# Small parameter loads moved to other queues and doubled, and one PSUM copy moved behind a gate pair, in a transformer-like block with an SSM and a mixture of experts

## The diff under test

SyncE's eight small loads go to ScalarE's queue and become fourteen: lam_re, lam_im and the four B and C parts are each loaded twice, the second time with the halves in the other place, so that B_sw and the swapped C come by DMA and by two more transposes. The two ScalarE copies and four of VectorE's copies go. The six `vrows` loads move from ScalarE's queue to GpSimd's. In the second gate round VectorE copies the first modulation rows after gate pair 2, not before it, and forms `A2_bc` after gate pair 3, not before it. Ahead of the w_out product TensorE waits for the last gate product and for the router's weights at once; before, it did so at tile 4 and at the first router product.

```diff
-        C_rows = work[:, 1024:1280].rearrange("p (b n) -> p b n", b=2)
-        lam_rows = work[0:G, 1536:1664].rearrange("p (s n) -> p s n", s=2)
+        C_rows = work[:, 1024:1536].rearrange("p (s b n) -> p s b n", s=2, b=2)
+        lam_rows = work[0:G, 1536:1792].rearrange("p (s n) -> p s n", s=2)
...
-            load(c_pk, a["c"].rearrange("b (p k) -> p (b k)", p=P), "c_in")
-            for s, name in enumerate(("ssm_lam_re", "ssm_lam_im")):
-                load(lam_rows[:, s, :], a[name].rearrange("l g p -> (l g) p"), "ssm_in")
-            load(t16[:, 0, :], bcast(a["ssm_log_dt"], G), "ssm_in")
-            for half, part in enumerate(("re", "im")):
-                load(C_rows[:, :, ST * half:ST * half + ST],
-                     a["ssm_c_" + part].rearrange("l (b g) h p -> (l g h) b p", b=2), "ssm_in")
-                load(B_st[ST * half:ST * half + ST, :, :], a["ssm_b_" + part].rearrange("l g p h -> p (l g) h"), "ssm_in")
...
+            at = 0
+            for name in ("b_mod", "norm1_g", "norm2_g", "b_in", "pool_scale", "ssm_b_glu"):
+                src = rows128(a[name])
+                gp.dma_start(vrows[at:at + src.shape[0], :], src).then_inc(sem("vrows_in"), 16)
+                at += src.shape[0]
...
-            pe.wait_ge(sem("ssm_in"), 16 * 7)
+            pe.wait_ge(sem("ssm_in"), 16 * 13)
             for s in range(2):
-                tp(ps[0:ST, 2, G * s:G * s + G], lam_rows[:, s, :], ident[0:G, 0:G])
-            for b in range(2):
-                last = tp(ps[:, 1, 128 * b:128 * b + 128], C_rows[:, b, :], ident[:, :])
+                tp(ps[:, 2, G * s:G * s + G], lam_rows[:, s, :], ident[0:G, 0:G])
+            for s in range(2):
+                for b in range(2):
+                    last = tp(ps[:, 1, 256 * s + 128 * b:256 * s + 128 * b + 128], C_rows[:, s, b, :], ident[:, :])
...
-            pe.wait_ge(sem("mul_done"), 4 * KD + 1)
+            pe.wait_ge(sem("mul_done"), 4 * KD + 2)
             pe.wait_ge(sem("mod_rows_done"), 1)
             pe.wait_ge(sem("wout_in"), 16)
+            pe.wait_ge(sem("rw_in"), 32)
             for t in range(J + 2):
                 if t < J:
-                    if t == 4:
-                        pe.wait_ge(sem("mul_done"), 4 * KD + 2)
...
-                    if j == 0:
-                        pe.wait_ge(sem("rw_in"), 32)
...
-            at = 0
-            for name in ("b_mod", "norm1_g", "norm2_g", "b_in", "pool_scale", "ssm_b_glu"):
-                src = rows128(a[name])
-                act.dma_start(vrows[at:at + src.shape[0], :], src).then_inc(sem("vrows_in"), 16)
-                at += src.shape[0]
+            act.dma_start(c_pk, a["c"].rearrange("b (p k) -> p (b k)", p=P)).then_inc(sem("c_in"), 16)
+            for s, name in enumerate(("ssm_lam_re", "ssm_lam_im")):
+                for half in range(2):
+                    act.dma_start(lam_rows[:, s, ST * half:ST * half + ST],
+                                  a[name].rearrange("l g p -> (l g) p")).then_inc(sem("ssm_in"), 16)
+            act.dma_start(t16[:, 0, :], bcast(a["ssm_log_dt"], G)).then_inc(sem("ssm_in"), 16)
+            for s, (first, second) in enumerate((("re", "im"), ("im", "re"))):
+                for half, part in enumerate((first, second)):
+                    act.dma_start(C_rows[:, s, :, ST * half:ST * half + ST],
+                                  a["ssm_c_" + part].rearrange("l (b g) h p -> (l g h) b p", b=2)).then_inc(sem("ssm_in"), 16)
+                    act.dma_start((B_st, B_sw)[s][ST * half:ST * half + ST, :, :],
+                                  a["ssm_b_" + part].rearrange("l g p h -> p (l g) h")).then_inc(sem("ssm_in"), 16)
             act.wait_ge(sem("c_in"), 16)
             fn(csil, c_pk, ACT.Sigmoid).then_inc(sem("csig_done"), 1)
-            act.wait_ge(sem("ssm_in"), 16 * 7)
-            fn(B_sw[0:ST], B_st[ST:P], ACT.Copy).then_inc(sem("b_swapped"), 1)
-            fn(B_sw[ST:P], B_st[0:ST], ACT.Copy).then_inc(sem("b_swapped"), 1)
...
-            for n in (0, ST):
-                v.tensor_copy(LR[n:n + ST], ps[0:ST, 2, 0:G])
-                v.tensor_copy(LI[n:n + ST], ps[0:ST, 2, G:2 * G])
-            v.tensor_copy(work[:, 512:768], ps[:, 1, 0:256])
-            v.tensor_copy(work[0:ST, 768:1024], ps[ST:P, 1, 0:256])
-            v.tensor_copy(work[ST:P, 768:1024], ps[0:ST, 1, 0:256]).then_inc(sem("params_read"), 1)
-            dve.wait_ge(sem("ssm_in"), 16 * 7)
+            v.tensor_copy(LR, ps[:, 2, 0:G])
+            v.tensor_copy(LI, ps[:, 2, G:2 * G])
+            v.tensor_copy(work[:, 512:1024], ps[:, 1, :]).then_inc(sem("params_read"), 1)
+            dve.wait_ge(sem("ssm_in"), 16 * 13)
...
-            dve.wait_ge(sem("b_swapped"), 2)
...
             with dve.Fori(0, 2) as n:
                 gate_pair(n, 1)
+            gate_pair(2, 1)
             dve.wait_ge(sem("mod_mm"), 1)
             v.tensor_copy(work[:, 0:2048], ps[:, 0:4, :].rearrange("p b n -> p (b n)")).then_inc(sem("mod_rows_read"), 1)
-            gate_pair(2, 1)
+            gate_pair(3, 1)
             dve.wait_ge(sem("mod_mm"), 2)
             dve.wait_ge(sem("n2_in"), 16)
             v.scalar_tensor_tensor(A2_bc, ps[:, 0:2, :].rearrange("p b n -> p (b n)"), 1.0, u2t[0], ALU.add, ALU.mult).then_inc(sem("mod_rows_done"), 1)
-            gate_pair(3, 1)
```

## The computation

```python
mod = silu(c) @ w_mod + b_mod                 # six rows of 1024: shift, scale, gate, twice
u   = rms_norm(h, norm1_g) * (1 + scale1) + shift1
u_ssm, u_pool, g_ssm, g_pool = split(u @ w_in + b_in)
a = s5_mixer(u_ssm, lam_re, lam_im, log_dt, b_re, b_im, c_re, c_im, ...)  # 16 groups, 64 states each
b = pool_mixer(u_pool, pool_w, pool_scale)    # causal windows 2, 4, 8, 16
h = h + gate1 * ((sigmoid(g_ssm) * (a @ w_proj_ssm) + sigmoid(g_pool) * (b @ w_proj_pool)) @ w_out)
u2 = rms_norm(h, norm2_g) * (1 + scale2) + shift2
h = h + gate2 * hier_moe(u2)                  # top 1 of 4 groups, then top 2 of 8 experts
out = rms_norm(h, norm_f_g)
```

## The kernel as it stood

| what | value |
|---|---|
| time, median of 3 | 1252.51 us (1250.49 to 1252.89) |
| profiled execution, its own time and span | 1252.89 us, 1251.3 us |
| TensorE busy | 1042.9 us (83%) |
| VectorE, ScalarE busy | 450.0 us (36%), 141.2 us (11%) |
| chain of waits, by engine | PE 71%, DMA 15%, DVE 7% |
| DMA from 5.2 to 38.5 us | 398 GB/s, all 16 engines busy |
| TensorE from 420 to 504 us | 84.00 us busy of 84.00 us, granted clock 1.00 |
| TensorE, L543 in the chain, 470.20 us on | 61.80 us without a gap, x144 |

### Its profile

One profiled execution on the slowest core, in us unless ns is written; L12 is line 12 of the kernel. 1 busy time (PEld: TensorE's weight loads), 2 busy tenths in 40 slices (PEclk: granted clock), 3 DMA queues, 4 the chain that ended last, 5 costly groups with the idle time before them and its releaser, 6 DMA issues.

```text
span 1251.3 us, 23848 instructions
## 1 busy us (share of the span) xinstructions
PE 1042.9 (83%) x9589; PEld 599.6 (48%) x9590; DVE 450.0 (36%) x973; ACT 141.2 (11%) x264; POOL 259.7 (21%) x395
## 2 busy tenths in 40 slices
PE   2899789999999999999955999997999965637930
PEld 0665334445444444455543666675667643424620
DVE  6962524487551212233344222222222211101228
ACT  6313020001110000011120000000000000000003
POOL 1001300040000000000001444443344432212426
PEclk9999889999999999999967999999999998878975
DMA  8700034526221107700071989999999899999646
GB/s 337 254 1 1 0 65 132 154 76 185 83 61 42 42 21 306 290 34 35 34 314 56 394 363 423 423 421 414 424 390 423 367 425 425 427 425 424 261 170 242
DMA packets 80013, 292.93 MB, mean 234 GB/s; under 512 B 13777, under 2 KB 54993, under 8 KB 66013
## 3 DMA queue, kind: packets, MB, share of 16 engines
q1 hardware_dynamic: 70864, 269.23, 54.7%
q0 software_dynamic: 7680, 18.89, 4.0%
q10 hardware_dynamic: 1437, 4.37, 0.9%
HBM read 274.96 MB, written 19.01 MB: 235 GB/s over the span
## 4 chain that ended last, share of the span: by engine, by line
PE 71%; DMA 15%; DVE 7%; issue 2%; SPq 1%; ACT 1%; POOL 1%; POOLq 0%; DVEq 0%; ACTq 0%
PE ps L543 39%; PE ps L772 19%; DMA arena<-in_moe_w_up_dram 12%; PE ps L782 9%; DMA arena<-in_w_mod_dram 2%; DVE arena L1018 2%; DVE work L1208 1%; SPq L281 1%; PE ps L628 1%; DVE work L1018 1%; PE ps L739 1%; PE ps L561 1%; DMA arena<-y_rows 0%; POOL small L526 0%; DVE H L1484 0%
## 5 line engine op out<-in xcount | busy, mean ns | idle before, releaser
L543 PE MATMUL ps<-arena 128*128 128x512 f32 (+3 forms) x1376 | 525.5, 542 | 5.8 <-DVE arena L1018 4.7
L772 PE MATMUL ps<-arena,gate_bc 128*32 128x256 f32 x5120 | 311.1, 397 | 89.0 <-DMA arena<-in_moe_w_up_dram 65.7
L543 PEld LDWEIGHTS ps<-arena 128*128 128x128 f32 x1376 | 253.6, 194 | 267.2 <-issue 262.7
L772 PEld LDWEIGHTS ps<-arena,gate_bc 128*32 128x32 f32 x5120 | 197.3, 115 | 193.2 <-issue 119.8
L1416 DVE STREAM_TRANSPOSE gate_bc<-sg 128x256 f32<-128x256 f32 x80 | 52.6, 657 | 324.4 <-PE ps L772 321.3
L782 PE MATMUL ps<-arena,gate_bc 128*32 128x256 f32 x2560 | 154.5, 379 | 1.0 <-DVE sg L1018 1.0
L782 PEld LDWEIGHTS ps<-arena,gate_bc 128*32 128x32 f32 x2560 | 96.8, 110 | 42.5 <-issue 1.4
L504 POOL DMA_INDIRECT y_rows<-sg,write_now x80 | 81.6, 1020 | 73.6 <-POOL write_now L501 70.0
L496 POOL DMA_INDIRECT sg<-u_rows,read_now x80 | 80.0, 1000 | 63.1 <-POOL read_now L493 63.1
L987 ACT ACTIVATE gate_bc<-ps 128x128 f32<-128x128 f32 x80 | 22.2, 278 | 500.5 <-PE ps L772 500.5
L473 POOL TENSOR_SCALAR small<-small 128x1 f32<-128x1 f32 x8 | 1.5, 192 | 342.9 <-ACT sg L958 342.9
(11 more groups left out here) (239 smaller groups left out, 548.8 us busy)
## 6 DMA issues: line engine op xcount, KB each, us to landing
arena<-in_moe_w_gate_dram SPq DMA_DIRECT2D x32, 2048.0 KB
arena<-in_moe_w_up_dram SPq DMA_DIRECT2D x32, 2048.0 KB
arena<-in_moe_w_down_dram SPq DMA_DIRECT2D x32, 2048.0 KB, 24.1
arena<-in_w_mod_dram SPq DMA_DIRECT2D x32, 512.0 KB, 3.5
arena<-in_w_mod_dram SPq DMA_DIRECT2D x8, 1024.0 KB, 20.4
arena<-in_w_in_dram SPq DMA_DIRECT2D x16, 512.0 KB, 5.1
arena<-y_rows SPq DMA_DIRECT2D x16, 512.0 KB, 9.7
H<-in_x_dram SPq DMA_DIRECT2D x4, 1024.0 KB, 8.0
```

What stands on the lines that cost most here:

```text
L543: last = mm(out, lhsT, rhs, start=(i == 0), stop=(i == len(pairs) - 1))
L772: last = mm(ps[TS * c:TS * c + TS, 0, 0:2 * P], xT[:, k, :], e_gu[s][:, :, k, P * c:P * c + P], start=(k == 0), stop=(k == KD - 1))
```

## Measured

Slower: a run takes 3.4% more time than it did.

The changed kernel took 1297.37 us (median; 1290.55 to 1298.66) against 1252.7 us, a ratio of 1.0337 with a 95% interval of 1.0285 to 1.039: 45 us slower. The forecast was 1273 us, with a range of 1254 to 1291 us, so the direction was right and the size less than half of what was measured.

What follows compares the result with a forecast made beforehand. The prediction put both changed places on the chain that sets the end, with TensorE paced by the w_mod stream at the start. It added 13 us there and 8.5 us in the gate round: 21 us, 1273 us, range 1254 to 1291 us.

Steps and rivals of the forecast that it cites:

- The queues alternate piece by piece: At the start, the DMA engines were expected to alternate between the small loads' queue and the large stream, piece by piece.
- The loads land near 35 us: At the start, most 64-byte B loads would wait until the stream has passed, near 35 us; small loads landed at 7.25 before.
- VectorE's idle time absorbs 13.6 us: Ahead of the pooling, VectorE's 13.64 us of idle time was subtracted from the late landing, leaving about +13 us.
- the sum of the forecast: Start of the kernel, VectorE: landing 35 less 7.3, less 1 of saved copies, less 13.6 idle, about +13 us.
- Issued until about 8.5 us: At the start, thirteen small loads instead of seven would be issued on the other queue until about 8.5 us.
- The gate round, forecast 8.5 us: Second gate round: TensorE waits 4.8 us after gate pair 2 and 3.7 us after the last pair, nothing absorbing it.

## Looking back

### Why the forecast had the direction and missed the size

**The main cause.** The small loads of the SSM's parameters were taken out of the queue ahead of x and put on a second queue beside it. The DMA engines then served the two queues packet by packet, one for one (445 and 445 packets from 12 to 20 us, 547 and 547 from 20 to 30 us), so that 64-byte pieces moved at the pace of 8 KB pieces, and the last one landed at 51 us and not at 7.2 us. The same fourteen loads on the same queue, with the x load made to wait for them, were through within 12 us (5664 packets), each B load 2.8 us behind its issue; and that kernel took 1278.8 us against the change's 1297.4 us, for all its later stream. With only the moved and doubled loads, and the gate round and the waits ahead of w_out as before, the kernel took 1283.1 us against 1251.2 us: 32 us, the larger part of the 45 us.

**"The queues alternate piece by piece": right.** This mechanism was as forecast. The Trainium skill, DMA: Bandwidth & Descriptors, section "Queues, rings and completion order", says that each engine goes round the queues that have work and switches at packet boundaries; by that rule, the equal counts are what the trace should show, and it does. That page of the Trainium skill puts 9 to 17 descriptors in a typical packet; in this profile every 64-byte piece is counted as a packet of its own (1024 pieces and 16 more packets in each B load), and the measurement decides.

**"The loads land near 35 us": the step that failed.** They landed at 51 us, and that term of the sum was 16 us too small. The forecast took the end of the w_mod stream for the end of the contention. But by 35 us ScalarE's queue had moved only 1,680 of its 5,664 packets, since in 30 us the stream offers only about as many turns as it has large pieces, and the loads behind it (w_in, the pooling weights, in smaller pieces) went on taking every second turn. Counting packets of both queues would have come near it: the small loads end when the other queue has moved as many packets as they have, or soon after it has run out (here it ran out after 5,184 packets, near 49 us). With eight loads moved and none doubled (2976 packets) that rule, used on the counts of the changed kernel's trace, put the landing at 40 us, and 40.8 us was measured.

**"VectorE's idle time absorbs 13.6 us": right.** VectorE's idle time ahead of the pooling shrank from 13.64 to 1.40 us. With the landing at 51 us the sum of the forecast reads 51 - 7.3 - 1 - 12.2 = 30.5 us, and TensorE's U transposes (its transposes of the SSM's input), which wait for that chain, came 29.8 us later.

**"Issued until about 8.5 us": wrong, and ScalarE's path was put at nothing.** The issues went on until 40.8 us: three of them held ScalarE for 8.59, 4.41 and 15.02 us, presumably because its queue was full, and it began its squares of x at 42.3 us and not at 10.5 us, although x itself was issued 4.5 us sooner. TensorE's w_mod products needed four normalized tiles of x and went on at 58.53 us (held by its own wait for the parameters, it had been ready only 1.35 us before); behind that, VectorE's chain held TensorE up for 2.67 us only. So ScalarE's path alone made the U transposes some 27 us late (29.8 less 2.67 us), and the forecast's sum for VectorE's chain comes out near the measured slip because the two paths are nearly equally long. With the loads moved but not doubled, landing at 40.8 us, VectorE's chain would have cost about 20 us (an estimate: 40.8 - 7.3 - 13.3, the last being how early that chain ended for the U transposes before); the kernel took 1282.0 us, 31 us more than before, because ScalarE's copies of B stood ahead of its work on x and waited for the same loads.

**The gate round, forecast 8.5 us: right in kind, 3.3 us short.** The forecast gave 4.8 us to the copy's new place behind a gate pair and 3.7 us to the waits ahead of w_out. Both stalls of TensorE came so, 4.54 us where VectorE's copy of the modulation rows stood behind a gate pair, and 3.58 us ahead of the w_out product. Put at nothing was the clock behind them. Ahead of each stall TensorE had worked at full clock; in the 3.6 us behind the first one the granted clock was 0.54, near the lower level of 1.2 GHz, and four matmuls took 3.53 us where they had taken 1.88 us; in the 4.2 us behind the second one it was 0.63. Stalls and slow restarts together made 11.8 us in the trace of the change, and 11.8 us again in the trace with the reordered gate round and its waits alone, where the kernel took 1267.5 us against 1251.2 us.

**What stays open.** The part at the start alone (+31.9 us) and the gate round alone (+16.3 us) add up to 48 us, the whole change is 45 us. Executions with the gate round alone lay at 1264.2 and 1264.5, but also at 1270.6 and 1272.6 us; in the last one two tiny GpSimd instructions next to VectorE's had taken 4.4 us more. So a term of that size comes and goes, and the two parts cannot be split more finely than that. Eight moved loads cost only about 1 us less than fourteen (1282.0 against 1283.1 us); that ScalarE's copies, which the run with eight loads kept, are the reason is read from one trace and was not tried separately. What the doubling would cost with those copies away, and what the move of the `vrows` loads costs by itself, no run shows; in the change `vrows` had landed by 13 us, long before TensorE's first transposes.

### What to carry to other kernels

Small, scattered loads that everything waits for belong ahead of the large stream, in its own queue or finished before it starts; a second queue gives them every other packet, not priority, so count packets, not bytes: they end when the stream has moved as many packets as they have, or has run out. Issue few of them from an engine that has work to do, since here one such issue held that engine for up to 15.02 us. And when a copy out of PSUM is moved behind other work, look whose next write waits for it: here 8.1 us of stalls at full clock cost 11.8 us, the rest in matmuls at the lower clock behind them.

### What the runs showed of the hardware

- While both had work, two hardware queues were served one packet each, whatever the size: 547 packets with 4.01 MB beside 547 with 0.04 MB, in 10 us.
- Issuing into a queue beside the stream can hold the engine: the issue of a 64 KB load in 64-byte or 256-byte pieces took up to 15.02 us, against 0.46 to 0.72 us with the stream not yet started.
- TensorE's granted clock was 1.00 until a stall of 4.54 us and 0.54 in the 3.6 us after it, then 0.99.
- GpSimd's `TENSOR_SCALAR` and `TENSOR_TENSOR` of 128x8 took 2.52 us each while VectorE ran instructions with two tensor inputs in SBUF, and ended about 0.1 us behind VectorE's row and instruction; in the kernel before they took 0.40 and 0.20 us, though VectorE was in the middle of the same kind of row. The Trainium skill, SBUF — State Buffer, section "Who interferes with whom", says that a VectorE instruction with two SBUF inputs contends with a GpSimd instruction that reads SBUF; the second of the two agrees with it (2.52 us beside one VectorE instruction of 2.62 us), while the 0.40 and 0.20 us show that it does not always cost time.
